# S5 within-chunk matrices: products per block, or one set of lag products copied to blocks

## The diff under test

TensorE multiplies C itself by B for each lag and transposes the result once. ScalarE copies it to the blocks of `toep`, GpSimd writes the zero blocks, and the products per block, the zero tile and the copy of B that they used are gone. ScalarE's order around them changes too, as does the wait ahead of the load of panel 2.

```diff
-            def within_chunks(a):
...
-                o = turn(("T", a), a)
-                mm(o[:, :], zero, high1_words[:, 0:512], start=True, stop=False, skip_group_check=True)
-                for q in range(4):
-                    i = 4 * a + q
-                    for r in range(2):
-                        for m in range(LC):
-                            ins = mm(o[32 * m:32 * m + 32, 128 * q + 32 * m:128 * q + 128], bd[:, r, i, :],
-                                     pq[:, r, i, 0:LC - m, :].rearrange("p l c -> p (l c)"), start=False,
-                                     stop=q == 3 and r == 1, skip_group_check=True)
-                filled(ins, ("T", a))
+            def lag_products():
+                pe.wait_ge(S["ct_negated"], 1)
+                pe.wait_ge(S["bst_ready"], 4)
+                o = turn("lags", 0)
+                for a in range(4):
+                    for r in range(2):
+                        for q in range(4):
+                            i = 4 * a + q
+                            ins = mm(o[32 * q:32 * q + 32, 128 * a:128 * a + 128], (ctpad[:, 0], cneg)[r][:, i, :],
+                                     bst[:, r, i].rearrange("p m c -> p (m c)"), start=r == 0, stop=r == 1, skip_group_check=True)
+                filled(ins, "lags")
+            def lag_transposes():
+                copied(pe, "lags")
+                transposes("lagT", [(128 * a, 128, 128, lagT[:, 128 * a:128 * a + 128]) for a in range(4)], 3)
...
-            within_chunks(0)
+            lag_products()
             chunk_inputs(0)
-            for a in range(1, 4):
-                within_chunks(a)
+            lag_transposes()
...
                     multiplied(sp, ("BT", 7))
-                    sp.wait_ge(S["bd_ready"], 1)
+                    multiplied(sp, "lags")
...
             compact(ctraw, ctpad, "ct_ready")
+            run(A_(cneg, ctpad[:, 1], ACT.Copy, scale=-1.0), "ct_negated")
...
-            def toep_out(a):
-                if a == 0:
-                    act.wait_ge(S["rot_ready"], 1)
-                o = multiplied(act, ("T", a))
-                run(cp(toep[:, 4 * a:4 * a + 4, :].rearrange("p q c -> p (q c)"), o[:, :]), frees=("T", a))
+            def lags_out():
+                o = multiplied(act, "lags")
+                run(cp(lagT, o[:, :]), frees="lags")
+            def toep_out():
+                act.wait_ge(S["rot_ready"], 1)
+                o = multiplied(act, "lagT").rearrange("p (i c) -> p i c", c=32)
+                for out, lo, n, shift in ((3, 0, 128, 0), (2, 0, 32, 32), (2, 32, 32, 32), (2, 64, 32, 32), (1, 0, 64, 64), (0, 0, 32, 96)):
+                    ins = cp(toep[lo:lo + n, :, 32 * out:32 * out + 32], o[lo + shift:lo + shift + n])
+                    if out:
+                        run(ins)
+                    else:
+                        run(ins, frees="lagT")
...
             b_out(3, 8)
+            lags_out()
             decays(0)
             u_out(2)
-            for a in range(4):
-                toep_out(a)
+            toep_out()
+            u_out(3)
             leading_parts(("in", 2))
-            u_out(3)
...
-            run(nc.vector.tensor_copy(bd, bst[:, :, :, LC - 1, :]), "bd_ready")
...
-            run(tt(zero, high1[:, 0, 0:128], high1[:, 0, 0:128], SUB), "zero_ready")
...
+            multiplied(pool, "lags")
+            for lo, n, cols in ((32, 32, slice(0, 32)), (64, 64, slice(0, 64)), (96, 32, slice(64, 96))):
+                run(nc.gpsimd.memset(toep[lo:lo + n, :, cols], 0.0), "toep_zeroed")
```

More of the change, by code:

```diff
@@ L161, in build @@
         condT = keep(KD, 32)
-        Z0 = keep.next + 2 * 512 + NTOK
         modrow = keep(3, 512)
@@ L185, in build @@
         zT = early(4, NTOK)
-        bd = at(RING * PANEL, 2, NST, 32)
         ctraw = at(W0 + 4096, 2, NST, 16)
@@ L212, in build @@
         factor_tmp = at(W0 + 3072, 2, NST, 2)
-        zero = part_at(Z0, 128)
+        cneg = modrow[:, 2, :].rearrange("p (s c) -> p s c", s=NST)
+        lagT = modrow[:, 2, :]
         du = [at(2 * PANEL + 3072, NTOK), at(2 * PANEL + 3072 + NTOK, NTOK), modrow[:, 0, 0:NTOK], modrow[:, 2, 0:NTOK]]
@@ L240, in build @@
         high1 = part_at(2 * PANEL, KD, NTOK)
-        high1_words = high1.rearrange("p k n -> p (k n)")
         highT = high1
@@ L359, in build @@
                  "silu_c row_ssq row_ms row_rstd xn_ready scales1 scales3 prompt_xT modulated_act modulated_dve first_ready disc_exp expin_ready ang_ready disc_sin rotation_ready zeroed "
-                 "zero_ready bb_ready ct_ready bst_ready bd_ready pq_ready u_copied ada_read decay_ready rot_ready scanned h_ready z_ready oT_ready rope_done "
+                 "bb_ready ct_ready ct_negated bst_ready pq_ready toep_zeroed u_copied ada_read decay_ready rot_ready scanned h_ready z_ready oT_ready rope_done "
                  "qx_ready kd_ready kz_ready o_ssq o_ms o_rstd og_ready merged x2_ready "
@@ L589, in chunk_inputs, with y_sum @@
                     filled(ins, ("bu", a, r))
-            def within_chunks(a):
+            def lag_products():
[12 more added lines that the diff above has]
+                transposes("lagT", [(128 * a, 128, 128, lagT[:, 128 * a:128 * a + 128]) for a in range(4)], 3)
+            def y_sum(a):
                 if a == 0:
+                    copied(pe, "lagT")
+                    pe.wait_ge(S["toep_zeroed"], 3)
                     pe.wait_ge(S["pq_ready"], 4)
-                    pe.wait_ge(S["bd_ready"], 1)
-                    pe.wait_ge(S["zero_ready"], 1)
-                o = turn(("T", a), a)
-                mm(o[:, :], zero, high1_words[:, 0:512], start=True, stop=False, skip_group_check=True)
-                for q in range(4):
-                    i = 4 * a + q
-                    for r in range(2):
-                        for m in range(LC):
-                            ins = mm(o[32 * m:32 * m + 32, 128 * q + 32 * m:128 * q + 128], bd[:, r, i, :],
-                                     pq[:, r, i, 0:LC - m, :].rearrange("p l c -> p (l c)"), start=False,
-                                     stop=q == 3 and r == 1, skip_group_check=True)
-                filled(ins, ("T", a))
-            def y_sum(a):
-                copied(pe, ("T", a))
                 pe.wait_ge(S["h_ready"], a + 1)
```

## What the kernel has to compute

```python
bu_re = jnp.einsum('blgj,gpj->blgp', uf, bb_re)
bu_im = jnp.einsum('blgj,gpj->blgp', uf, bb_im)
...
ap_re, ap_im, x_re, x_im = lax.associative_scan(_ssm_combine, elems, axis=1)
...
y = (jnp.einsum('blgp,gjp->blgj', x_re, c_re.astype(f32))
     - jnp.einsum('blgp,gjp->blgj', x_im, c_im.astype(f32))
     + d_skip.astype(f32).reshape(S5_GROUPS, S5_GROUP) * uf)
```

## Where the time went without the edit

| | us |
|---|---|
| time, median of 3 runs (681.0 to 683.7) | 681.33 |
| time of the profiled execution | 683.86 |
| its span in the profile | 682.1 |
| TensorE busy (PE) | 623.1 (91%) |
| VectorE busy (DVE) | 298.5 (44%) |
| ScalarE busy (ACT) | 201.9 (30%) |
| GpSimd busy (POOL) | 103.9 (15%) |

### One profiled run, no edit

One profiled execution on the slowest core, in us unless ns is written; L12 is line 12 of the kernel. 1 busy time (PEld: TensorE's weight loads), 2 busy tenths in 40 slices (PEclk: granted clock), 3 DMA queues, 4 the chain that ended last, 5 costly groups with the idle time before them and its releaser, 6 DMA issues.

```text
span 682.1 us, 9039 instructions
## 1 busy us (share of the span) xinstructions
PE 623.1 (91%) x3577; PEld 389.9 (57%) x3577; DVE 298.5 (44%) x438; ACT 201.9 (30%) x384; POOL 103.9 (15%) x139
## 2 busy tenths in 40 slices
PE   1789999999999899999999999989999999779894
PEld 0257888877766577766887788634444443223331
DVE  5799878436326476333774927600000000000026
ACT  5378824332434113112001216022212222122312
POOL 6890000002001221001000000211111112110101
PEclk9989999999999899999999999899999999898998
DMA  9953030279665557665263967899999999999972
GB/s 366 426 189 100 41 123 18 110 264 371 274 234 219 186 182 299 246 247 216 66 242 121 404 255 293 345 360 424 414 421 420 418 421 419 420 419 423 376 278 92
DMA packets 30701, 190.03 MB, mean 279 GB/s; under 512 B 5867, under 2 KB 6639, under 8 KB 15556
## 3 DMA queue, kind: packets, MB, share of 16 engines
q1 hardware_dynamic: 21444, 168.55, 61.7%
q0 software_dynamic: 7920, 18.18, 7.5%
q10 hardware_dynamic: 1296, 2.73, 1.0%
HBM read 183.19 MB, written 16.40 MB: 293 GB/s over the span
## 4 chain that ended last, share of the span: by engine, by line
PE 73%; DMA 18%; SPq 3%; DVE 3%; issue 1%; ACT 1%; POOL 0%; DVEq 0%; ACTq 0%; POOLq 0%
PE bank L535 36%; DMA weights<-in_p_up 11%; PE bank L899 10%; PE bank L929 5%; DMA weights<-in_p_ada 4%; PE bank L633 3%; PE bank L513 2%; PE bank L484 2%; PE bank L544 2%; SPq L1131 1%; PE bank L621 1%; SPq L1090 1%; DMA working<-in_p_ada 1%; PE bank L603 1%; PE bank L588 1%
## 5 line engine op out<-in xcount | busy, mean ns | idle before, releaser
L535 PE MATMUL bank<-parts,parts 128*128 128x512 f32 x1080 | 258.0, 398 | 0.7 <-DVE parts L1662 0.7
L535 PEld LDWEIGHTS bank<-parts,parts 128*128 128x128 f32 x1080 | 201.3, 188 | 54.0 <-issue 5.9
L1990 DVE TENSOR_TENSOR working<-working,bank 128x256 f32<-128x256 f32 x16 | 6.7, 421 | 191.0 <-ACT working L1445 191.0
L899 PE MATMUL bank<-weights,working 128*64 128x512 f32 x320 | 73.3, 605 | 5.6 <-DMA weights<-in_p_up 5.5
L899 PEld LDWEIGHTS bank<-weights,working 128*64 128x64 f32 x320 | 26.4, 140 | 50.1 <-issue 44.4
L1676 DVE TENSOR_TENSOR parts<-weights,parts 128x4096 fp32r<-128x4096 f32 (+1 forms) x10 | 40.0, 3999 | 32.0 <-ACT parts L1261 31.8
L899 PE MATMUL bank<-working 128*64 128x512 f32 x192 | 44.7, 613 | 3.8 <-DMA working<-in_p_up 3.7
L929 PE MATMUL bank<-weights,working 128*64 128x512 f32 x176 | 40.3, 598 | 6.2 <-issue 4.5
L1464 ACT ACTIVATE working<-bank,working 128x512 f32<-128x512 f32 x32 | 20.3, 683 | 58.1 <-PE bank L929 58.1
L1445 ACT ACTIVATE working<-bank 128x256 f32<-128x256 f32 x16 | 6.1, 383 | 96.9 <-PE bank L899 96.9
L1261 ACT CAST parts<-weights 128x4096 fp32r<-128x4096 f32 x9 | 32.6, 3627 | 6.0 <-DMA weights<-in_p_in 3.7
(11 more groups left out here) (303 smaller groups left out, 717.8 us busy)
## 6 DMA issues: line engine op xcount, KB each, us to landing
weights<-in_p_up SPq DMA_DIRECT2D x18, 2048.0 KB, 24.1
weights<-in_p_in SPq DMA_DIRECT2D x11, 2048.0 KB, 10.8
weights<-in_p_down SPq DMA_DIRECT2D x10, 2048.0 KB, 19.4
working<-in_p_up SPq DMA_DIRECT2D x8, 2048.0 KB, 22.6
working<-in_p_ada SPq DMA_DIRECT2D x12, 1024.0 KB, 6.8
working<-in_p_down SPq DMA_DIRECT2D x10, 1024.0 KB, 22.1
weights<-in_p_ada SPq DMA_DIRECT2D x4, 2048.0 KB, 19.0
working<-in_p_up SPq DMA_DIRECT2D x8, 1024.0 KB, 25.4
```

Source lines behind the costliest of these rows:

```text
L535: ins = mm(o[:, :], x[:, k, 128 * t:128 * t + 128], w[:, k, lo:lo + 512], start=k == 0 and n == 0, stop=k == kt - 1 and n == 2)
L899: ins = mm(ps[2 + u][64 * e:64 * e + 64, :], xgT[:, u, k, 64 * e:64 * e + 64], up_places[place][e][:, o_:o_ + 512], start=k == 0, stop=k = ...
```

## Timing with the edit

Change in run time: +1.2%.

The changed kernel takes 689.88 us (median of 8 runs, 686.38 to 692.39), the kernel before 681.3 us (median of 8 runs, 678.4 to 683.99). The ratio is 1.0118, with a 95% interval of 1.0090 to 1.0145: slower, by 1.2%. The profiled execution took 692.39 us, the longest of the eight, and its span is 690.6 us.

The account below looks back on a forecast made before the run. TensorE was taken as the limit; its 6.4 us gain would be lost waiting for banks, ending about 2.7 us later, plus about 1.7 us slow restart: a shift of about 4.2 us to 685.5 us, range 682.0 to 688.0 us.

Parts of the forecast that it names:

- a wait of TensorE: At chunk inputs 2: TensorE comes at about 80.7 us, idles some 9 us for banks, ends that piece about 2.7 us later.
- slow restart: TensorE's work after the wait at chunk inputs 2 would run slowly at first, adding about 1.7 us.
- The gain of the products: Within-chunk matrices on TensorE: about 9.0 us of path becomes about 2.5 us, first split product about 6.4 us earlier.
- The rest follows TensorE and shifts by the sum: All work after the wait and restart at chunk inputs 2 would shift later by about 4.2 us.
- The strongest other way: VectorE or ScalarE reaches states(1) early enough; 6.4 us remain, time 675 us; chance of faster by over 0.5% is 0.08.

## Review

### Why the prediction was right about the direction and wrong about the size

The kernel became slower, 689.88 us against 681.3 us (ratio 1.0118, 1.0090 to 1.0145). Forecast were 685.5 us, with a range from 682 to 688 us: a loss of 4.2 us, put down to a wait of TensorE (about 2.7 us later than before) and a slow restart behind it (1.7 us). The measured loss is 8.6 us. By the first y sum, behind the wait, it is 5.96 us (100.40 us and 94.44 us); the rest arises later, in work that the change does not touch.

**The main cause: TensorE waits for two PSUM banks. Forecast, and shown.** The argument was that the shorter products bring TensorE to chunk inputs 2 earlier, while VectorE frees the banks later, because ScalarE now does u_out(3) ahead of the leading parts of panel 2, on which VectorE's next work waits. The trace after shows this wait, 9.58 us up to 90.00 us, and each link of the argument: the leading parts were to move VectorE by 5.7 us and moved it by 6.0 us (78.45 to 84.44 us), TensorE was to come at about 80.7 us and came at 80.4 us, and the first bank was to be free near 89.6 us and was used from 90.0 us on. With the two VectorE operations that free these banks moved ahead of that work, and nothing else changed, the kernel took 680.84 us: 9.0 us less, level with the kernel before (ratio 0.9982, 0.9943 to 1.0021). With only ScalarE's order put back it took 684.26 us; so the order is about 5.6 us of the loss (ratio to before 1.0022, 0.9985 to 1.0058, against 1.0118 with the new order).

**The gain of the products: right in size, and not kept.** The saving on TensorE was put at 6.4 us; its first split product came about 6.7 us earlier (67.25 and 73.96 us). It went into the wait, since the path there is ScalarE, then VectorE. Even in ScalarE's old order 4.8 us of waiting remained and the time stayed level with that of before.

**The term that was mis-sized: the slow restart.** It was put at 1.7 us, from 32 records that took 12.25 us after a short wait and 10.32 us otherwise (1.9 us apart). After the idle stretch of 9.58 us chunk inputs 2 took 3.70 us and not 1.76 us, and the next 24 records 6.70 us and not 5.60 us: 1.94 + 1.10 = 3.0 us. The granted clock was 0.50 from 90.0 to 93.7 us, against 1.00 before; the work after the stop ran at the lower of the two levels, 1.2 GHz, since the clock had fallen during the wait. The Trainium skill (TensorE: Matmul & The Clock Gate, Part 1) says that the array's clock is set by how busy TensorE has recently been; the trace agrees, with the clock at half behind the idle stretch and 3.70 us for work of 1.76 us. Chunk inputs 2 started 2.9 us later than before (90.00 and 87.08 us), and with these 3.0 us the loss at the first y sum was 5.96 us, where about 4.2 us were forecast for the whole shift (the forecast's own 2.7 and 1.7 us make 4.4 us).

**The step that failed: "The rest follows TensorE and shifts by the sum".** The rest did not only shift: in the traces 8.5 us of span are lost, of them 2.6 us behind the first y sum, as the net of a gain and a larger loss. Taking 384 records of products and weight loads out of TensorE's program moved a branch over a skipped loop, 240 instructions into a block of 256 where it had been 111 (counted in the compiled programs), and TensorE stood idle 6.12 us ahead of its last sums, which then took 6.36 us and not 3.70 us. The same idle time came, 5.4 us, in the kernel before once its program was lengthened by 129 instructions at its head, and it vanished from the changed kernel with 127 instructions more there. So it follows the length of TensorE's program ahead of the branch and nothing else of the change. Programs about one block apart in length (the kernel before, and the changed one with the 127 instructions) both lack the idle time, and two about two blocks apart (the changed kernel, and the one before with the 129) both have it; that speaks for the place within a block, though only two places were tried. The Trainium skill (Runtime: NRT & Kernel Launch, section Instruction fetch mechanics) says: "A taken branch whose target isn't in the current 2-page window forces a DMA fetch of the target page before execution can continue". The trace agrees: one instruction packet of 16 KB is moved in just this stretch of 6.1 us, and one in the idle stretch of each of the three other programs that have it, while without it the packet came at least 9.9 us before the sums. The cost here was 5.3 to 6.1 us of idle time in four programs, and 2.2 to 3.0 us of slow sums behind it.

**What this is worth in all.** Of the eight programs with a trace, four have the branch at either place. In the tail the later place costs about 8 us, but the four with the branch there have no wait for the retention states, which the four others have (1.6 to 3.1 us, in one of them followed by a slow stretch), and are 3.0 to 6.6 us quicker through the heads and up to the experts. Net, moving the branch to the earlier place lowered the medians by 2.9, 2.1 and 1.3 us (689.88 to 686.99, 684.26 to 682.12, 680.84 to 679.50), and moving it to the later place in the kernel before raised the median by 1.9 us (681.66 to 683.51). All four go one way, but in each pair the intervals overlap, so the net size is not settled: some 1 to 3 us. The added instructions blur it too: with them the first y sum came 1.0 us earlier in one pair and 0.5 to 1.7 us later in the others. Why the heads differ with the place is open. The state load that TensorE waits for is issued when a store of the states has landed, and it was issued 6.0 to 7.3 us after that store in the four programs with the wait and 4.6 to 4.8 us after it in the others; what made the store late was not isolated.

**The strongest other way did not come.** It was that VectorE is early enough for the banks not to hold TensorE, with a time of 675 us. It was not; but when it was made so, the changed kernel took 680.84 us and not the 675 us forecast for that case: the tail's idle time was still in it, and a further wait of 2.45 us at chunk inputs 3 with the slow work behind it, some 4.4 us together. With the branch in its old place as well it was 679.50 us, just below the kernel before (0.9966, 0.9937 to 0.9996).

### What to carry to other kernels

Before work is shortened on the busiest engine, find what releases its next step: here the banks came from VectorE, which waited for ScalarE, and a shorter TensorE only waited longer, and started again at half clock. When a change also reorders another engine's list, price the reorder by itself; undoing one swap of two calls gave back 5.6 us of 8.6 us here. When a change lengthens or shortens an engine's program, look at the branches behind it: idle time put down to "issue" after a branch, with an instruction packet in it, can belong to the program's layout and not to the idea under test.

### What the runs showed of the hardware

- A skipped loop can cost 5.3 to 6.1 us on TensorE, or nothing, by where the branch stands in the instruction stream: idle at 240 instructions into a block of 256 (four programs), none at 111 (four programs), by a count in the compiled programs. In the four with idle time a 16 KB instruction packet starts inside it, 2.8 to 3.0 us before work goes on.
- TensorE's clock after a stop: after 9.58 us of idle time the granted clock was 0.50 and work of 1.76 us took 3.70 us; after 4.8 us of idle time the same work also took 3.70 us; after 2.45 us, ahead of chunk inputs 3 in the two programs in which VectorE frees the banks early, 2.81 and 3.60 us.
- 127 instructions that only test a raised semaphore are not free: TensorE's first products came at 18.6 us and not at 15.3 us.
